# Four seams and the step of two attentions: operations reordered between the engines of a three-block kernel

**Trace summary.** The page is one execution under the profiler, slowest core; times in us unless marked ns, Lnnn a source line. Parts: engine busy times, 40 slices in busy tenths (PEclk is TensorE's granted clock), DMA queues, the critical chain, the costliest instruction groups (busy, mean ns, idle before and its releaser), DMA issues.

```text
span 4461.5 us, 50533 instructions
## 1 busy us (share of the span) xinstructions
PE 4125.1 (92%) x15840; PEld 2814.7 (63%) x15840; DVE 2284.9 (51%) x4440; ACT 1312.1 (29%) x2895; POOL 2272.5 (51%) x3002
## 2 busy tenths in 40 slices
PE   7999987877887888899999999999999999999998
PEld 4467853333333333388876677888888867768887
DVE  6967586777767676533135544332232164435332
ACT  2224222222222222333223323332332233323322
POOL 4334743333333333466664365665656645447664
PEclk8999999899999999999999999999999999999999
DMA  5112289999999999722321122223323312212222
GB/s 138 48 50 88 81 318 427 427 427 427 427 427 426 427 418 427 294 100 97 96 90 58 46 97 65 96 94 96 98 96 96 96 60 71 69 57 95 99 95 84
DMA packets 158294, 806.08 MB, mean 181 GB/s; under 512 B 17232, under 2 KB 21760, under 8 KB 92544
## 3 DMA queue, kind: packets, MB, share of 16 engines
q0 software_dynamic: 73728, 536.90, 28.6%
q1 hardware_dynamic: 79648, 260.15, 17.8%
q10 hardware_dynamic: 4704, 6.42, 0.8%
HBM read 798.17 MB, written 5.24 MB: 180 GB/s over the span
## 4 chain that ended last, share of the span: by engine, by line
PE 68%; DMA 15%; DVE 12%; DVEq 2%; issue 2%; ACT 1%; POOL 0%; ACTq 0%; POOLq 0%; SPq 0%
PE bank L732 17%; PE bank L734 17%; PE bank L733 17%; PE bank L1075 6%; DMA rows_w<-in_peer_uv,expert 5%; DMA rows_x<-in_peer_uv,expert 5%; DMA rows_o<-in_peer_uv,expert 3%; PE bank L821 1%; DVE rows_w L2156 1%; DVE rows_o L2156 1%; DVE rows_x L2156 1%; PE bank L1177 1%; DVE hst L1929 1%; DMA work<-in_peer_uv,expert 1%; DMA raw<-in_w 1%
## 5 line engine op out<-in xcount | busy, mean ns | idle before, releaser
L607 POOL TENSOR_TENSOR wl<-raw,wh 128x256 fp32r<-128x256 f32 (+1 forms) x1952 | 1529.2, 813 | 611.9 <-ACT wh L1570 579.0
L732 PE MATMUL bank<-xh,wh 128*128 128x512 f32 x2368 | 945.8, 399 | 4.9 <-POOL wl L607 3.3
L734 PE MATMUL bank<-xh,wl 128*128 128x512 f32 x2368 | 925.4, 391 | 0.0
L733 PE MATMUL bank<-xl,wh 128*128 128x512 f32 x2368 | 924.1, 390 | 0.0
L732 PEld LDWEIGHTS bank<-xh,wh 128*128 128x128 f32 x2368 | 445.6, 188 | 147.9 <-issue 50.2
L1570 ACT ACTIVATE wh<-raw 128x1024 fp32r<-128x1024 f32 x296 | 312.2, 1056 | 703.1 <-PE bank L734 534.9
L734 PEld LDWEIGHTS bank<-xh,wl 128*128 128x128 f32 x2368 | 445.3, 188 | 95.0
L733 PEld LDWEIGHTS bank<-xl,wh 128*128 128x128 f32 x2368 | 446.0, 188 | 89.0 <-issue 1.9
L2188 DVE TENSOR_TENSOR work<-bank,rstd 128x512 f32<-128x512 f32 x176 | 121.3, 691 | 537.3 <-PE bank L734 535.9
L1075 PE MATMUL bank<-rows_w,diag 128*128 128x512 f32 x624 | 317.2, 659 | 83.5 <-ACT diag L1536 83.5
L1075 PE MATMUL bank<-rows_o,diag 128*128 128x512 f32 x640 | 314.2, 641 | 78.1 <-ACT diag L1536 78.1
(11 more groups left out here) (423 smaller groups left out, 6217.1 us busy)
## 6 DMA issues: line engine op xcount, KB each, us to landing
raw<-in_w_l SPq DMA_DIRECT2D x324, 512.0 KB, 3.2
raw<-in_w SPq DMA_DIRECT2D x58, 512.0 KB, 3.3
raw<-in_w_l SPq DMA_DIRECT2D x64, 448.0 KB, 3.3
raw<-in_w_l SPq DMA_DIRECT2D x48, 256.0 KB, 2.6
raw<-in_w SPq DMA_DIRECT2D x16, 256.0 KB, 2.6
bias_scratch<-brow ACTq DMA_DIRECT2D x1, 3072.0 KB, 33.1
raw<-in_uq_l SPq DMA_DIRECT2D x8, 384.0 KB, 2.9
rows_o<-in_peer_uv,expert POOLq DMA_INDIRECT x160, 19.4
```

The source lines that it names most:

```text
L607: last = gp.tensor_tensor(wl[:, slot, c], raw[:, rslot, c], f32(wh[:, slot, c]), ALU.subtract)
L732: pe.matmul(bank[b][:], wh[:, slot, c], ah, start=k == 0, stop=False)
L733: pe.matmul(bank[b][:], wh[:, slot, c], al, start=False, stop=False)
L734: mm = pe.matmul(bank[b][:], wl[:, slot, c], ah, start=False, stop=k == last)
```

**Old kernel.**

| what | value |
|---|---|
| median of 3 runs | 4463.36 us (4462.41 to 4465.34) |
| profiled execution: its own time, its span | 4463.61 us, 4461.5 us |
| busy share of the span: PE, DVE, POOL, ACT | 92%, 51%, 51%, 29% |
| mean granted TensorE clock | 0.971 |
| chain that ended last: PE, DMA, DVE | 68%, 15%, 12% |
| data moved by the gathers (software DMA queue) | 536.90 MB of 806.08 MB |
| PE idle in front of L1075, waiting for ACT's diagonals | 240.7 us |

**Reference program.**

```python
# first block, once
xn = rms_norm(h, ln1_g)
u_s5, q, k, v, gate_logits = split(xn @ w_in)
y_s5 = s5_mixer(u_s5, ...) @ w_s5_branch                 # linear recurrence over the 512 tokens
y_attn = sliding_window_attention(q, k, v, ...) @ w_attn_branch   # 16 heads, blocks of 128 keys
h = h + (g_s5 * y_s5 + g_attn * y_attn) @ w_out
xn2 = rms_norm(h, ln2_g)
s = einsum('thkd,hknd->thkn', xn2 @ w_query, sub_keys)   # 8 heads, 2 x 128 sub keys
expert, gate = top 16 of the 256 sums of the two top 16, softmax
w = gate * gelu(einsum(xn2, u_tab[expert]))              # 128 experts a token
h = h + einsum(w, v_tab[expert])
# second block, for l in (0, 1)
x = x + 0.5 * swiglu(rms_norm(x), w13, w2)
oa, ob, oc = diff_attention, window_gqa (8 heads, window 128), mla
x = x + sum_n(gate_n * (o_n @ w_branch_n)) @ w_out
x = x + 0.5 * swiglu(rms_norm(x), w13, w2)
return rms_norm(x)
```

**Change tried.** The start of the first block: ACT makes the recurrence's scalars between the squares of the norm and not behind all of them, with the sine and cosine behind the square root. Ahead of the recurrence it makes the first half turns before it reads the fifth product beside it, and it waits for the turned matrix.

```diff
+                    if k in beside:
+                        beside[k]()
                 use.next("squ", n - 1)
-                if beside:
-                    beside()
                 if use["xn"] > 0:
...
                 act.wait_ge(summed.sem, summed.at(use.next("total"), l))
...
-                        full, dst = hi(k)
...
             act.wait_ge(made, 3)
-            norm(KD, None, lambda k: x[:, k, :], lambda k: (x_loaded[k // (KD // 2)], 16), D, operand_hi, scan_scalars)
+            act.activation(warm[:], eps[:], ACT.Square)
+            norm(KD, None, lambda k: x[:, k, :], lambda k: (x_loaded[k // (KD // 2)], 16), D, operand_hi,
+                 {1: scan_step, 3: scan_decay, KD: scan_turns})
...
-            def read_beside(i):
-                for stage, jj in beside_s5(i):
+            def read_beside(i, first=0, last=None):
+                for stage, jj in beside_s5(i)[first:last]:
                     if stage == "gate_s":
                         gate(AT_1["gate_s"], jj, None, gate_s[:, jj, :], cs[:, jj:jj + 1])
                         continue
...
-            read_beside(0)
-            act.wait_ge(loaded, LOADS)
-            act.activation(cc_neg[:], cc[:, 1, :, :], ACT.Copy, scale=-1.0)
+            read_beside(0, 0, BEFORE_S5 - 1)
             act.wait_ge(s5_start, 1)
+            act.wait_ge(summed.sem, summed.at(bb_turned, None))
...
             half_turns(0)
+            read_beside(0, BEFORE_S5 - 1)
+            act.wait_ge(loaded, LOADS)
+            act.activation(cc_neg[:], cc[:, 1, :, :], ACT.Copy, scale=-1.0)
```

```diff
-            for j in range(pairs + 5):
-                if j < pairs and j % 2 == 0:
...
+            for j in range(0, pairs + 6, 2):
+                if j < pairs:
...
+                if j >= 6:
+                    values_1(j - 5)
                 if 4 <= j < pairs + 4:
-                    i = j - 4
-                    pe.wait_ge(prob_ready.sem, prob_ready.at(i + 1, None))
...
+                    turn_1(j - 4)
                 if j < pairs:
-                    linear(AT_1["gate_a"], j // 4, None, normed, share=(j % 4, 4))
-                if j >= 5:
-                    i = j - 5
...
-                    if i % 4 == 3:
-                        mm.then_inc(summed.sem, 1)
+                    linear(AT_1["gate_a"], j // 4, None, normed, share=(j // 2 % 2, 2))
+                if 4 <= j < pairs + 4:
+                    turn_1(j - 3)
+                    values_1(j - 4)
```

```diff
-        FIRST_ROWS = RING_ROWS[:5] + ["raw"] + RING_ROWS[5:]
+        FIRST_ROWS = RING_ROWS[:5] + ["raw", "w1", "w3", "x0", "x2", "w0", "w2", "x1", "x3"]
...
+                elif row_of[n] == "x0":
+                    gp.wait_ge(x_half_read, 1)
                 elif row_of[n] in ("w1", "w3"):
...
-            linear(query, 6, None, normed)
-            pe.wait_ge(*read_at(query, 4, None))
-            pe.wait_ge(*read_at(query, 5, None))
-            token_vectors(0)
-            linear(query, 7, None, normed)
+            pe.wait_ge(w_split.sem, w_split.at(query.tile0 + 8, None))
+            for k in range(KD):
+                if k == KD // 2:
+                    pe.wait_ge(*read_at(query, 4, None))
+                    pe.wait_ge(*read_at(query, 5, None))
+                    token_vectors(0)
+                c = slice(k * P, (k + 1) * P)
+                for j in (6, 7):
+                    b, k_use = chunk_bank(query, j)
+                    slot = (query.tile0 + j) % RING
...
+                    pe.matmul(bank[b][:], wh[:, slot, c], xh[:, k, :], start=k == 0, stop=False)
+                    pe.matmul(bank[b][:], wh[:, slot, c], xl[:, k, :], start=False, stop=False)
+                    mm = pe.matmul(bank[b][:], wl[:, slot, c], xh[:, k, :], start=False, stop=k == KD - 1)
+                    if k == KD // 2 - 1 and j == 7:
+                        mm.then_inc(x_half_read, 1)
+                    if k == KD - 1:
+                        mm.then_inc(product.sem, 1)
             pe.wait_ge(*read_at(query, 6, None))
             pe.wait_ge(*read_at(query, 7, None))
...
-            for q, heads in ((0, (0,)), (0, (1,)), (1, both)):
-                pick_keys(q, heads)
-                pick_pairs(q, heads)
-                pick_experts(q, heads)
+            for h in both:
+                pick_keys(0, (h,))
+                pick_pairs(0, (h,))
+                pick_experts(0, (h,))
             gates_of(0)
-            gates_of(1)
+            read_scores(2)
             dve.tensor_copy(next_gain[:], lc_all[:, 0:KD])
...
+                    if q == 0:
+                        if g == 1:
+                            pick_keys(1)
+                        if g == 2:
+                            pick_pairs(1)
+                        if g == 3:
+                            pick_experts(1)
+                        if g == 4:
+                            gates_of(1)
+                            pick_keys(2)
+                        if g == 5:
+                            pick_pairs(2)
+                        if g == 6:
+                            pick_experts(2)
+                    elif q + 2 < WINDOWS:
```

```diff
+                            if up == "up1" and j == 2:
+                                sp.wait_ge(p_mixed, NB * PICKS - 2)
...
-            gp.drain()
...
-                        split(a_.tile0 + n, l, KD)
+                        split(a_.tile0 + n, l, KD, behind_fetch=n + 1 + (RING if up == "up2" else 0))
...
+                    if tc == NB - 1 and k == KD // 2:
+                        mm.then_inc(p_turn, 1)
+                        pe.wait_ge(p_kept, NB + 1)
                     mm = pe.transpose(duo[tc % 2][:, k * P:(k + 1) * P], kept[:, k * P:(k + 1) * P], ident[:])
                 mm.then_inc(p_turn, 1)
...
+                        if h == 0 and n == NB * PICKS - 1:
+                            mm.then_inc(p_mixed_half, 1)
                     mm.then_inc(p_mixed, 1)
             turn_back(NB - 1)
...
+                if tc < NB - 1:
+                    act.wait_ge(p_mixed, (tc + 1) * PICKS)
+                    act.activation(kept[:], summing, ACT.Copy).then_inc(p_kept, 1)
+                    return
+                act.wait_ge(p_mixed_half, 1)
+                act.activation(kept[:, 0:T], summing[:, 0:T], ACT.Copy).then_inc(p_kept, 1)
+                act.wait_ge(p_mixed, NB * PICKS)
+                act.activation(kept[:, T:2 * T], summing[:, T:2 * T], ACT.Copy).then_inc(p_kept, 1)
...
-                sizes = [QUAD] * (WINDOW // QUAD) if q < WINDOWS - 1 else [QUAD] * (WINDOW // QUAD - 1) + [1] * QUAD
+                sizes = [QUAD] * (WINDOW // QUAD) if q < WINDOWS - 1 else [QUAD] * (WINDOW // QUAD - 3) + [1] * (3 * QUAD)
...
             keep(NB - 1)
+            for k in range(KD):
+                c = PEER_OUT + k
+                high_and_square(k, None, next_gain[:, k:k + 1], (acc_read[c % 4].sem, c // 4 + 1))
             act.wait_ge(p_pick, WINDOWS + 1)
             for t, name in consts_l:
                 act.dma_start(t[:], d[name]).then_inc(late_loaded, 16)
...
-            dve.wait_ge(p_turn, NB)
-            for k in range(KD):
-                c = PEER_OUT + k
-                part = x[:, k, (NB - 1) * P:NB * P]
-                dve.tensor_tensor(part, part, duo[(NB - 1) % 2][:, k * P:(k + 1) * P], ALU.add).then_inc(acc_read[c % 4].sem, 1)
-            settle()
-            for k in range(KD):
+            for half in range(2):
+                dve.wait_ge(p_turn, NB + half)
+                for k in range(4 * half, 4 * half + 4):
+                    c = PEER_OUT + k
+                    part = x[:, k, (NB - 1) * P:NB * P]
+                    dve.tensor_tensor(part, part, duo[(NB - 1) % 2][:, k * P:(k + 1) * P], ALU.add).then_inc(acc_read[c % 4].sem, 1)
+                settle()
+                if half == 0:
+                    low_and_add(0, None, next_gain[:, 0:1])
+            for k in range(1, KD):
                 low_and_add(k, None, next_gain[:, k:k + 1])
```

```diff
+                        elif br == "b":
+                            dve.wait_ge(*whole_at(AT_L["br_b"], j, l))
+                            b, _k = chunk_bank(AT_L["br_b"], j)
+                            dve.scalar_tensor_tensor(bank[b][:], g_, 1.0, bank[b][:], ALU.add, ALU.mult)
+                            settle()
+                            dve.tensor_tensor(mix[:, j, :], mix[:, j, :], bank[b][:], ALU.add).then_inc(acc_read[b].sem, 1)
                         else:
-                            t_ = work[:, 2 + j % 2, :]
-                            readout(AT_L[f"br_{br}"], j, l, lambda ps, t_=t_, g_=g_: dve.scalar_tensor_tensor(t_, g_, 1.0, ps, ALU.add, ALU.mult))
+                            dve.wait_ge(*whole_at(AT_L["br_c"], j, l))
+                            b, _k = chunk_bank(AT_L["br_c"], j)
+                            ins = dve.scalar_tensor_tensor(bank[b][:], g_, 1.0, bank[b][:], ALU.add, ALU.mult)
+                            if j > 1:
```

(113 more changed lines are left out.)

39 lines of the change are left out of this document (14 added, 25 removed).

**Estimate beforehand.** The limit differs by stage: DVE in the recurrence, DMA in the gathers, PE in the attentions and layers. Seams priced singly sum to 34 us: 4463.4 - 34 = 4429.4 us, said as 4429, likely range 4417 to 4446 us.

**After the run.** The kernel needs nearly the same time, 0.35% less.

The changed kernel took 4446.74 us (median of 7 runs, 4444.39 to 4447.67) against 4462.41 us for the kernel before in the same runs (4458.7 to 4465.34). The ratio is 0.9965 with a 95% interval from 0.9956 to 0.9975: faster by about 16 us, where 34 us were forecast, and just outside the range given. The profiled execution took 4444.39 us, its span is 4442.5 us, 19.0 us less than before; this trace is from the lower end of the runs.

The account below looks back on a forecast made before the run.

Parts of the forecast that it names:

- The start of the gathers: Where the gathers begin, DMA at 79 GB/s for want of free buffers: earlier buffers and earlier dots return about 8 us.
- The start: Before the first product and first turn: about 5 us from PE's wait, 7 us from DVE's, 12 us passing on.
- The attentions: Products between other shapes: halving their number in 16 pairs, three times over, saves slow first passes, about 8 us.
- The other way that the forecast gave: Two-item step: PE waits for ACT's copy, 1.3 us in each of 48 steps, 62 us, near 4499 us; slower 0.03.
- The end of the gathers: Last twelve picks and first layer product: single picks, halves and splits made earlier give about 5 us.
- The mix in PSUM: The mix made in PSUM: worth about 1 us, as PE hardly waits there.

**Why the kernel gained 16 us and not 34.**

The kernel is faster mainly because of three things that the traces show. At the start the recurrence is entered 12 us earlier, of which 8 us remain. At the end of the gathers POOL's drain of 10.57 us no longer stands ahead of the layer tiles, and the last picks go through singly: 6.6 us. The attentions' longer steps give 4.3 us. The changed kernel took 0.9965 of the time of the kernel before; with the old drain put back alone 0.9976 (4451.56 us), with the old attentions alone 0.9971 (4452.37 us), and the kernel before with the change of the start alone took 0.9985. It gained less than half of the 34 us mainly because the start of the gathers, where the change had reordered most, gave 2.5 us and not 8: DVE stood 15.0 us for one exponential that lay on ACT behind the reads of two products.

In what follows the lead is how much earlier the same matmul starts than in the kernel before.

Step by step against the forecast of 12, 8, 5, 8 and 1 us:

- **The start of the gathers, 8 us forecast, 2.5 us measured: the step that failed most.** The forecast read the hole in the DMA (79 GB/s from 600 to 605 us) and TensorE's idle time as a matter of free buffers and of picks made too early, and took the reordered DVE stream to start its dots at once. It didn't follow what those dots still wait for: DVE makes the gates first, the gates need ACT's exponential, and ACT's stream has the reads of the last two query products ahead of it, which the change had itself made finish together, at 592 us. DVE stood 15.0 us. With the exponential alone moved ahead of these two reads the first dot came at 588.2 and not 596.1 us, the 5 us of the hole went from 61 to 434 GB/s, the seam gave 7.4 us, near the 8 forecast, and the kernel took 4440.18 us, 0.9946 of the time before. What the two more row buffers do by themselves no run shows.
- **The start, 12 us forecast.** DVE makes each step of the recurrence with two scans. The first one did come 12.0 us earlier (103.1 to 91.1 us): ACT's square root no longer waits for the recurrence's scalars, and DVE's wait for ACT's half turns (11.9 us) became one of 4.7 us for a product that TensorE makes behind the fifth one, as forecast. But the forecast held that this passes on because DVE is full. DVE's work itself grew: while it stood waiting in the kernel before, POOL split weights; now both run at once, and DVE's scan takes 1.58 instead of 1.23 us. The first step of the recurrence took 15.4 us and not 11.4, the second 12.4 and not 11.2. With POOL's splits held back until the first step was done it took 12.8 us, but the second rose to 16.7, so the cost follows POOL's work. 8.0 us remained ahead of the first attention, 6.2 to 7.8 in five other kernels with the same start, and 4.4 with the splits held back.
- **The attentions, 8 us forecast, 4.3 us measured.** The saving per step was sized rightly: the distance of two steps in the first attention falls from 6.41 and 6.85 to 6.25 and 6.67 us, 0.17 us, and 8 us in 48 steps is 0.167; the forecast took it from the first matmul of a product behind another shape (0.48 and not 0.40 us), and the starts in the kernel before bear it out, 0.32 us apart on either side of a product (396.41 to 396.73, 397.66 to 397.98 us) and 0.23 within it. But it comes only where the pipeline is full, 12 or 13 steps in the first attention and about 11 in each layer; the steps at the head gain nothing, and in branch b the tail gives 0.4 to 0.7 us back. The other way that the forecast gave, TensorE waiting 1.3 us a step for ACT's copies, didn't come about: the steps got shorter.
- **The end of the gathers, 5 us forecast, 6.6 us measured.** The lead grows by 3.9 us over the single picks and the halves and by 2.8 us where POOL's split had been waited for. The two need each other: with the drain put back the lead grew by 3.9 us too, then fell by 5.5 as the first layer product waited 10.17 us for POOL. That POOL had been kept by its drain, and that leaving it out only postpones its cost, was in no step of the forecast. In the changed kernel the next drain takes 9.62 us at the first split of branch a and costs TensorE 2.4 us (4.0 us in the kernel with the old attentions and in the one with POOL's splits held back); with a drain added between the up and the down products neither that drain nor the split cost TensorE anything (the kernel took 0.9962 of the time before, not clear of the changed kernel's 0.9965).
- **The mix in PSUM, 1 us forecast, about 0.4 us in the two layers.** With the old attentions as much is lost at the tail of branch b, so it may be worth less; no run has it alone.

In sum: 34 forecast, less 4 at the start, 5.5 at the gathers' start, 3.7 in the attentions, 2.4 for the postponed drain and 0.6 in the mix, with 1.6 more at the gathers' end, gives 19.4, and the trace has 19.6. The median gained 16 us: the profiled execution of the changed kernel is 2.4 us below its median, and that of the kernel before 1.2 us above its own. The terms are those of one trace each, and the lead at the start and at the end of the gathers varies by 1 to 3 us between traces. Within the gathers, at 949.5 us of the kernel before, the seam of their start has given 1.7 to 2.8 us in all five traces with the changed kernel's order there. At 1821.6 us it is 2.5 us in two of them, near 1.3 in two and 0 in one: three have lost 1.4 to 1.8 us in between, about the distance of two gathers (1.7 us). Why these three and not the others stays open.

**What to carry to other kernels.**

When work is moved earlier on one engine, follow every input of its first instruction through the instruction stream of the engine that makes it: an engine that works in order holds a small thing behind a large wait, and the reordering may have lengthened that wait. A drain taken out isn't always gone, as the 9.62 us of the next one show here: look for it in that engine's stream, and give it a place where the consumer has tiles in hand. A lead at the entry of a full engine isn't a lead at its exit if the idle time that is filled was the time in which a neighbour worked undisturbed.

**What the runs showed of the hardware.**

The first drain on POOL behind a long series of indirect DMAs was long wherever it stood: 10.57 us in the kernel before, 13.63 us in the same kernel with the new start, 16.58 us in the changed kernel with the old drain put back, 9.62 us in the changed kernel some 375 us after the last gather was issued, and 12.09 us with a drain added some 250 us after it. The next one in the kernel before took 1.23 us (1867.9 us). In the two late cases part of the drain lies beside the work in front of it, and POOL stands 8.50 and 8.75 us: about the same at both places. Directly behind the gathers it ends at a fixed distance from the last of them: POOL stands 24.27, 24.26 and 24.25 us from the end of its last indirect DMA instruction in the kernel before, in the changed kernel with the drain put back and in the kernel before with the new start, though the drain began at 1856.94, 1839.64 and 1846.64 us. What POOL does in that time no row shows. The Trainium skill, "Perfetto Trace Analysis", section "DMA Instruction — SWDGE (GPSIMD)", says that the profiler's end of such an instruction is the end of descriptor generation and not of the transfer; the trace agrees, with 0.93 us for the last such instruction in the kernel before and 19.4 us from issue to landing (median of 160).

A DVE operation of 128x512 with both inputs in SBUF was slower while POOL split weights: 1.58 and 1.69 us and not 1.23 and 1.20 for the scans, 1.35 and not 0.69 for a product, while one with an input in PSUM kept its 0.69 us.
